# Expert choice of an encoder block: one list of 1040 per expert, or two half lists merged, with most rounds inside the out-projection

## The edit

Meta rows become tile 0 and the twelve full tiles follow. The prompt list of an expert is cut into two halves of 520, in partitions 0 to 15 and 32 to 47; the sample list of 528 goes to partitions 64 to 79. Eight of 17 rounds run over the two halves, four in each of two tile slots of the out-projection; the last nine run over all three lists after the last tile. Each half yields 130 in falling order; the second is reversed by a matmul with a flip matrix, and slot by slot the larger of the two is kept. The credit for the weight ring is given at the start, so SyncE asks for the first four pieces after its last tile store, and ScalarE splits them after the last out-projection.

```diff
+PART = (N_PROMPT + N_META) // 2
+LANES = 80
+ROUNDS_P = -(-CAP_P // 8)
+ROUNDS_S = -(-CAP_S // 8)
+EARLY = ROUNDS_P - ROUNDS_S
+
...
+        def c_tile(T):
+
+            return FULL if T == 0 else T - 1
+
+        def c_rows(T):
+            return TAIL if T == 0 else P
         w_in_v = w_in.rearrange("(k p) n -> p k n", p=P)
...
+            for T in range(2):
+                c_loads(T)
+            sp.dma_start(flip[:, :], flip_in).then_inc(flip_rows, 16)
+            for T in range(NT):
+                if T + 2 < NT:
+                    c_loads(T + 2)
+                c_stores(T)
+
+
+            sp.wait_ge(wo_lo_done, KD)
...
                 result_rows(e, 1)
 
             act.sem_inc(ye_a, 1)
+            act.wait_ge(o_ready, NT)
             for n in range(LEAD):
                 split_hi(0, n)
             xe_hi_part(0)
...
                             yT_done):
                 dve.sem_inc(started, CREDIT)
+            dve.sem_inc(lo_done, NRAW)
 
             dve.memset(half_neg[:, :], -0.5).then_inc(consts_dve, 1)
...
+            def best_eight(r, lanes):
+
+                own.settle(dve)
+                top = top_v[0:lanes, 8 * r:8 * r + 8]
+                own.mark(dve.max(top, aff[0:lanes, :]))
+                own.settle(dve)
+                own.mark(dve.max_index(top_i[0:lanes, 8 * r:8 * r + 8], top, aff[0:lanes, :]))
+                own.mark(dve.match_replace(aff[0:lanes, :], top, aff[0:lanes, :], -1.0))
+
+            def prompt_rows():
+
+                dve.wait_ge(affT_evac, 1 + PT + CREDIT)
+                own.mark(dve.tensor_copy(aff[0:N_EXP, 0:N_META], aff_all[:, N_REAL:N_REAL + N_META]))
+                own.mark(dve.tensor_copy(aff[0:N_EXP, N_META:PART], aff_all[:, 0:PART - N_META]))
+                own.mark(dve.tensor_copy(aff[32:32 + N_EXP, 0:PART], aff_all[:, PART - N_META:N_PROMPT]))
+
+            for T in range(2):
+                heads_scaled(T)
...
+            for T in range(NT):
+                h2_columns(T)
+                if T + 2 < NT:
+                    mix_lo(T + 2)
+                softmax_rows(T)
+                if T + 3 < NT:
+                    heads_scaled(T + 3)
+                if T == PT + 1:
+                    prompt_rows()
+                if PT + 1 <= T < NT - 2:
+                    first = (T - PT - 1) * EARLY // 2
+                    for r in range(first, first + EARLY // 2):
+                        best_eight(r, 48)
+                if T + 2 < NT:
+                    residual(T + 2)
 
 
 
             dve.wait_ge(affT_evac, NT + CREDIT)
...
+            own.mark(dve.tensor_copy(aff[64:64 + N_EXP, 0:N_META], aff_all[:, N_REAL + N_META:NTOK]))
+            own.mark(dve.tensor_copy(aff[64:64 + N_EXP, N_META:N_META + N_SAMPLE], aff_all[:, N_PROMPT:N_REAL]))
+            for r in range(EARLY, ROUNDS_P):
+                best_eight(r, LANES)
             own.settle(dve)
-            for r in range(-(-CAP_P // 8)):
-                top = top_v[:, 8 * r:8 * r + 8]
-                own.mark(dve.max(top, aff[:, :]))
-                own.settle(dve)
-                own.mark(dve.max_index(top_i[:, 8 * r:8 * r + 8], top, aff[:, :]))
-                own.mark(dve.match_replace(aff[:, :], top, aff[:, :], -1.0))
-                own.settle(dve)
-
-            own.mark(dve.tensor_copy(top_f[:, :], top_i[:, :]))
+
+            S0 = 8 * EARLY
+            own.mark(dve.tensor_copy(top_f[0:48, :], top_i[0:48, :]))
+            own.mark(dve.tensor_copy(top_f[64:LANES, S0:], top_i[64:LANES, S0:]))
             own.settle(dve)
...
+            parts = ((0, 0, CAP_P, -N_META, N_REAL, slots, 0), (32, 0, CAP_P, PART - N_META, None, rivals, 0),
+                     (64, S0, CAP_S, N_PROMPT - N_META, N_REAL + N_META, slots, CAP_P))
...
             dve.memset(mx0[:, 0, :], 0.0).then_inc(slots_ready, 1)
             dve.wait_ge(slotT_ready, 1)
-            for hh in range(2):
-                own.mark(dve.tensor_copy(idxT[:, hh, 0:N_EXP], ps[0:HS, hh * P:hh * P + N_EXP]))
-                own.mark(dve.tensor_copy(gateT[:, hh, 0:N_EXP], ps[0:HS, (2 + hh) * P:(2 + hh) * P + N_EXP]))
+            rest = CAP_P - HS
+            own.mark(dve.tensor_copy(rivalsT[:, 0, :, :], ps[0:HS, BANK:BANK + 2 * N_EXP].rearrange("p (n o) -> p n o", n=2)))
+            own.mark(dve.tensor_copy(rivalsT[0:rest, 1, :, :],
+                                     ps[0:rest, BANK + 2 * N_EXP:BANK + 4 * N_EXP].rearrange("p (n o) -> p n o", n=2)))
+            own.settle(dve)
+            dve.memset(mx0[:, 0, :], 0.0).then_inc(rivals_done, 1)
+            ours = ps[0:HS, 0:4 * N_EXP].rearrange("p (h n o) -> p h n o", h=2, n=2)
+            own.mark(dve.tensor_copy(gateT[:, :, :], ours[:, :, 1, :]))
+            own.mark(dve.tensor_copy(rowT[:, :, :], ours[:, :, 0, :]))
+            dve.wait_ge(rivals_ready, 1)
+            own.settle(dve)
+            theirs = ps[0:HS, 2 * BANK:2 * BANK + 4 * N_EXP].rearrange("p (h n o) -> p h n o", h=2, n=2)
+            own.mark(dve.tensor_tensor(wins[:, :, :], gateT[:, :, :], theirs[:, :, 1, :], ALU.is_ge))
+            own.mark(dve.tensor_tensor(rowT[:, :, :], rowT[:, :, :], theirs[:, :, 0, :], ALU.subtract))
+            own.settle(dve)
+            own.mark(dve.tensor_tensor(rowT[:, :, :], rowT[:, :, :], wins[:, :, :], ALU.mult))
+            own.mark(dve.tensor_tensor(gateT[:, :, :], gateT[:, :, :], theirs[:, :, 1, :], ALU.max))
+            own.settle(dve)
+            own.mark(dve.tensor_tensor(rowT[:, :, :], rowT[:, :, :], theirs[:, :, 0, :], ALU.add))
+            own.settle(dve)
+            own.mark(dve.tensor_copy(idxT[:, :, :], rowT[:, :, :]))
             own.settle(dve)
             dve.memset(mx0[:, 0, :], 0.0).then_inc(idx_ready, 1)
             own.flat()
...
-            dve.sem_inc(lo_done, NRAW)
...
+            pe.sem_inc(dn_ready, KD)
             pe.wait_ge(slots_ready, 1)
-            for n, src in enumerate((slot_r, slot_g)):
-                for hh in range(2):
-                    off = (2 * n + hh) * P
-                    ins = pe.transpose(ps[0:HS, off:off + N_EXP], src[:, hh * HS:(hh + 1) * HS], ident[0:N_EXP, 0:N_EXP])
+            pe.wait_ge(flip_rows, 16)
+            rest = CAP_P - HS
+            for hh, r0, m in ((0, rest, HS), (1, 0, rest)):
+                for n in range(2):
+                    off = BANK + (2 * hh + n) * N_EXP
+                    pe.transpose(ps[0:m, off:off + N_EXP], rivals[:, n, r0:r0 + m], ident[0:N_EXP, 0:N_EXP])
+            for hh in range(2):
+                for n in range(2):
+                    off = (2 * hh + n) * N_EXP
+                    ins = pe.transpose(ps[0:HS, off:off + N_EXP], slots[:, n, hh * HS:(hh + 1) * HS], ident[0:N_EXP, 0:N_EXP])
             ins.then_inc(slotT_ready, 1)
+            pe.wait_ge(rivals_done, 1)
+            for hh, rows in ((0, HS), (1, rest)):
+                off = 2 * BANK + 2 * hh * N_EXP
+                ins = pe.matmul(ps[0:HS, off:off + 2 * N_EXP], flip[0:rows, hh * HS:(hh + 1) * HS],
+                                rivalsT[0:rows, hh, :, :], start=True, stop=True)
+            ins.then_inc(rivals_ready, 1)
...
+        "flip": np.concatenate([np.eye(HS, dtype=np.float32)[::-1],
+                                np.eye(HS, HS, CAP_P - 2 * HS, dtype=np.float32)[::-1]], axis=1),
```

More of the change, by code:

```diff
@@ L128, in build @@
 def build(nc, x_all, w_in, w_out, w_router, w_gate, w_up, w_down, rpb, meta_bias, lambdas, vecs,
-          final_norm, rope, ident_in, pair_mask, y):
+          final_norm, rope, ident_in, flip_in, pair_mask, y):
     acc_d = nc.dram_tensor("residual_rows", (NTOK, D), f32, kind="Internal").ap()
@@ L249, in build @@
         aff_all = R("aff_all", [N_EXP, NTOK])
-        aff = R("aff", [48, N_PROMPT + N_META])
+        aff = R("aff", [LANES, N_SAMPLE + N_META])
         junk2 = R("junk2", [P, 2, D])
@@ L253, in build @@
         lg_a = R("lg_a", [P, 2, N_EXP])
[L254 to L259, removed]
+        top_v = R("top_v", [LANES, 8 * ROUNDS_P])
+        top_i = R("top_i", [LANES, 8 * ROUNDS_P], u32)
+        top_f = R("top_f", [LANES, 8 * ROUNDS_P])
+        top_m = R("top_m", [LANES, 8 * ROUNDS_P])
+        slots = R("slots", [N_EXP, 2, SLOTS])
+        rivals = R("rivals", [N_EXP, 2, CAP_P])
+        flip = R("flip", [HS, 2 * HS])
+        rivalsT = R("rivalsT", [HS, 2, 2, N_EXP])
+        wins = R("wins", [HS, 2, N_EXP])
+        rowT = R("rowT", [HS, 2, N_EXP])
         assert R.off <= after_w
@@ L331, in build @@
         slots_ready, slotT_ready, idx_ready = sem("slots_ready"), sem("slotT_ready"), sem("idx_ready")
+        flip_rows, rivals_done, rivals_ready = sem("flip_rows"), sem("rivals_done"), sem("rivals_ready")
         raw_in = [sem(f"raw_in{b}") for b in range(NRAW)]
@@ L617, in _, with c_loads, c_stores @@
                         sp.dma_start(mix_d[t * P:t * P + rows, col:col + P], mix[0:rows, g % MIXR, :]).then_inc(mix_out[g % MIXR], 16)
-            def c_loads(T, b, rows):
-                if not isinstance(T, int) or T >= 2:
```

(187 more changed lines are left out.)

4 lines of the change are left out of this document (removed).

## The program it belongs to

```python
affinity = jax.nn.softmax((hf @ w_router).astype(jnp.float32), axis=-1)
cap = EC_CAPACITY_FACTOR * n_tok // N_EXPERTS
gate, idx = lax.top_k(affinity.T, cap)
xe = hf[idx]
a = jnp.einsum('ecd,edf->ecf', xe, w_gate)
b = jnp.einsum('ecd,edf->ecf', xe, w_up)
ye = jnp.einsum('ecf,efd->ecd', jax.nn.silu(a) * b, w_down) * gate[..., None].astype(h.dtype)
out = jnp.zeros_like(hf).at[idx.reshape(-1)].add(ye.reshape(-1, D))
```

## The kernel as it stood

| what | us |
|---|---|
| time, median of 3 | 3298.07 |
| the profiled execution: its own time | 3294.05 |
| its span | 3292.2 |
| TensorE busy (share of the span) | 2999.3 (91%) |
| VectorE busy | 1901.7 (58%) |
| ScalarE busy | 1482.0 (45%) |
| idle time of VectorE before the residual add of the tile before the tail | 11.10 |
| last router column of the last tile copied to `aff_all` | 1297.32 to 1297.51 |
| first request for expert weights issued | 1366.77 |
| fourth weight piece split by ScalarE | 1383.63 to 1385.54 |

### Profiler output for the unedited kernel

How to read it: one execution, slowest core, us unless ns; L and a number is a source line. 1 busy time by engine, 2 the same in 40 slices (tenths; PEclk the granted TensorE clock), 3 DMA queues, 4 the chain that set the end, 5 groups by cost and what they waited for, 6 DMA issues and landing times.

```text
span 3292.2 us, 50201 instructions
## 1 busy us (share of the span) xinstructions
PE 2999.3 (91%) x19541; PEld 2802.1 (85%) x19541; DVE 1901.7 (58%) x2985; ACT 1482.0 (45%) x2506; POOL 168.6 (5%) x177
## 2 busy tenths in 40 slices
PE   3999999998987996199999999999999999999993
PEld 3988888776864785199999999999999999999993
DVE  5123235655656224776676667667666766766672
ACT  3233323333334221165565556556555655655562
POOL 1000000000001000001000100100000011011001
PEclk7999999999988897599999999999999999999996
DMA  4222221101011331377777777777777777777774
GB/s 142 75 71 68 70 68 32 36 27 31 23 61 42 104 126 51 109 233 225 235 239 228 235 225 242 227 234 237 228 235 228 239 231 230 239 227 235 230 226 169
DMA packets 637750, 528.05 MB, mean 160 GB/s; under 512 B 30742, under 2 KB 618550, under 8 KB 637538
## 3 DMA queue, kind: packets, MB, share of 16 engines
q1 hardware_dynamic: 629346, 499.38, 48.4%
q0 software_dynamic: 8192, 25.70, 3.8%
HBM read 472.28 MB, written 40.79 MB: 156 GB/s over the span
## 4 chain that ended last, share of the span: by engine, by line
PE 61%; issue 31%; DVE 3%; DMA 2%; POOL 1%; ACT 1%; SPq 1%; ACTq 0%; DVEq 0%; POOLq 0%
PE ps L1760 37%; PE ps L1761 17%; PE ps L1687 5%; DMA xt<-x_all_dram 1%; PE ps L1805 1%; DVE top_i L1328 1%; DVE top_v L1326 1%; DVE aff L1329 1%; PE ps L1754 1%; DMA raw<-w_up_dram 0%; PE ps L1705 0%; POOL rstd L1818 0%; DMA y_dram<-yo 0%; POOL rstd_d L1818 0%; DVE x L1268 0%
## 5 line engine op out<-in xcount | busy, mean ns | idle before, releaser
L1760 PE MATMUL ps<-xe,w_hi 128*128 128x392 f32 x4096 | 1195.2, 364 | 8.0 <-DVE xe L1371 8.0
L1761 PE MATMUL ps<-xe,w_lo 128*128 128x196 f32 x4096 | 1034.1, 252 | 0.0
L1358 DVE TENSOR_TENSOR w_lo<-raw,w_hi 128x2048 fp32r<-128x2048 f32 x384 | 875.7, 2284 | 11.6 <-ACT w_hi L683 11.6
L1761 PEld LDWEIGHTS ps<-xe,w_lo 128*128 128x128 f32 x4096 | 783.8, 191 | 0.0
L1760 PEld LDWEIGHTS ps<-xe,w_hi 128*128 128x128 f32 x4096 | 769.9, 188 | 8.3 <-DVE xe L1371 8.3
L683 ACT ACTIVATE w_hi<-raw 128x2048 fp32r<-128x2048 f32 x384 | 732.1, 1911 | 92.0 <-DMA raw<-w_gate_dram 75.3
L1760 PE MATMUL ps<-hid,w_hi 128*128 128x392 f32 x2048 | 609.4, 366 | 0.0
L1761 PE MATMUL ps<-hid,w_lo 128*128 128x196 f32 x2048 | 516.8, 252 | 0.0
L1761 PEld LDWEIGHTS ps<-hid,w_lo 128*128 128x128 f32 x2048 | 391.4, 191 | 0.0
L1760 PEld LDWEIGHTS ps<-hid,w_hi 128*128 128x128 f32 x2048 | 384.5, 188 | 0.0
L1391 DVE TENSOR_TENSOR gusum<-ps,part 128x392 f32<-128x392 f32 x256 | 145.1, 567 | 394.5 <-ACT part L683 394.5
(11 more groups left out here) (167 smaller groups left out, 3214.3 us busy)
## 6 DMA issues: line engine op xcount, KB each, us to landing
raw<-w_gate_dram SPq DMA_DIRECT2D x128, 1024.0 KB, 5.3
raw<-w_up_dram SPq DMA_DIRECT2D x128, 1024.0 KB, 5.2
raw<-w_down_dram SPq DMA_DIRECT2D x128, 1024.0 KB, 5.4
wqkv<-w_in_dram SPq DMA_DIRECT2D x24, 512.0 KB, 3.9
xt<-x_all_dram SPq DMA_DIRECT2D x12, 512.0 KB, 4.8
v_na<-v SPq DMA_DIRECT2D x64, 96.0 KB, 2.3
mixed_heads<-mix SPq DMA_DIRECT2D x96, 64.0 KB
mixs<-mixed_heads SPq DMA_DIRECT2D x12, 512.0 KB, 4.9
```

Source lines behind the costliest of these rows:

```text
L1358: dve.tensor_tensor(w_lo[:, n % NW, :], raw[:, n % NRAW, :], w_hi[:, n % NW, :].bitcast(f32), ALU.subtract).then_inc(lo_done, 1)
L1760: pe.matmul(out, w_hi[:, slot, cols], x.rearrange("p h n -> p (h n)"), start=first, stop=False)
L1761: return pe.matmul(out[:, 0:SLOTS], w_lo[:, slot, cols], x[:, 0, :], start=False, stop=last)
```

## A guess before measuring

VectorE alone was taken to set most of the time between last router column and first expert matmul. Terms 45 + 1 - 4 - 1.5 + 6.5 = 47 us saved gave 3251 us, range 3243 to 3263 at 8 in 10.

## Timing with the edit

The kernel now needs 1.5% less time.

The changed kernel took 3251.36 us (median of 4 runs, 3249.34 to 3252.48) against 3298.19 us (4 runs, 3295.13 to 3308.86): a ratio of 0.9852 with a 95% interval of 0.9829 to 0.9874. Its profiled execution took 3252.48 us over a span of 3250.7 us, the one of before 3294.05 us over 3292.2 us.

What follows compares the result with a forecast made beforehand.

Steps and rivals of the forecast that it cites:

- Halving the list: Choice on VectorE: a pass over 528 columns takes 0.70 us, a round 2.2; nine late rounds 20 us for 64.8, 45 saved.
- smaller copies: Copies into the lists for the choice: about 1 us more saved.
- Eight rounds are free: Out-projection tile slots: four rounds need 9.9 us with copies, 8.9 without, fit VectorE's 11.49 and 11.10 us idle, cost nothing.
- The merge: After the last round: second set of transposes, two flips and six dependent small operations add about 4 us.
- Order of the tiles: Last tile now 128 rows: its router chain about 2 us longer, partly given back by the short first tile; 1.5 net.
- The head of the expert stage: Before the first expert matmul: with weight pieces loaded and split during the choice, about 6.5 of 7.98 us waiting go.
- The gather: Between indices and gathered rows: 11.5 us after the indices, stays or gets a little shorter.
- The clock in the expert stage: Rounds overrun slots; expert stage, about 1900 us, runs at 3% lower clock, costing 57 us: 3308 us; slower 0.02.

## Looking back

### Why the prediction came out right, and the steps that were off

The main cause of the 46.8 us is the choice of the experts' rows, which stood alone on the path between the last router column and the expert stage. Counted from that column to the conversion of its indices after the last round it took 66.38 us before and 20.54 us after, 45.84 us less. Two things make it up. Rounds over 528 instead of 1040 columns take 2.21 us instead of 3.81: with the half lists but every round after the last tile the choice took 39.21 us, so 27.17 us are the width. Eight rounds and the three copies ahead of them in idle time of VectorE are the other 18.67 us: put back behind the last tile they took the kernel to 3271.76 us, against 3302.59 us of the kernel before on the same chip.

- **Halving the list.** A pass was priced at 0.70 us and a round at 2.2 by a slope of 1.05 ns per column between two different operations, one of 1040 and one of 256 columns. Measured: 0.70 us and 2.21, with 48 partitions, and 2.22 with 80; the slope of the round's own first pass is 1.05 ns too (1.24 to 0.70 us over 512 columns). The forecast of 45 us plus 1 for smaller copies met 45.84.
- **Eight rounds are free.** They were to need 9.9 and 8.9 us of gaps of 11.1 and 11.5. After them 1.59 and 2.80 us are left, and taking them out left the last residual add where it was within 0.04 us, counted from the start of the stage. Right.
- **The merge.** Forecast 4 us, measured 2.96 (5.67 instead of 2.71 us from conversion to indices): oversized by 1.
- **Order of the tiles.** Forecast a cost of 1.5 us net, measured 0.93; with the order changed alone 0.92 as well. But both parts of the sum were too small. The last router chain was to grow by 2 us and grew by 4.5 (10.85 to 15.34 us from the last residual add to the last router column), the short first tile was to give back 0.5 and gave 3.6, all of it by the fourth residual add (68.20 us after the stage's start with the order changed alone, 71.92 before). So the net was near by errors that cancel. The error in the chain is mostly the clock, as the rows below show.
- **The head of the expert stage.** Forecast 6.5 us, measured 6.35 (10.85 to 4.50 us from gathered rows to the first expert matmul). With only the weight requests put back behind the choice it was 10.89 us again. Right.
- **The gather.** It was to stay or get a little shorter. This step missed: it got 0.45 us longer (11.53 to 11.98), and 1.8 us longer in the kernel before with only its weight requests moved ahead. The four executions with late weights lie at 11.00 to 11.61 us. GpSimd's two issues take 2.24 and 1.66 us after the change and 1.22 and 0.97 with late weights, where VectorE is not subtracting to make the low parts of the weights beside them. With those subtractions of the changed kernel held back by 1.4 us the rows came 0.9 us sooner.
- **The clock in the expert stage.** The strongest way to a slower kernel was a granted clock 3% lower in that stage, a size that no row gave. It did not occur: from the first expert matmul to the end 1903.2 us before and 1902.5 after, with a granted clock of 1.00 from 1400 to 1800 us in both.

Timeline of TensorE after: the router of a tile in mid-stage, then the transposes and router of the last two tiles:

```profile
1122.04 1.96 PE L1754 MATMUL ps<-w_rt,h2T 128*128 128x16 f32 x16 [0.70 <-DVE h2T L1291]
...
1290.00 1.03 PE L1747 MATMUL ps<-ident,xn 128*128 128x128 f32 x8
1292.61 2.30 PE L1754 MATMUL ps<-w_rt,h2T 128*128 128x16 f32 x16 [1.57 <-DVE h2T L1291]
...
1296.87 1.94 PE L1747 MATMUL ps<-ident,xn 128*128 128x128 f32 x8 [0.45 <-ACT aff_all L701]
1300.13 3.60 PE L1754 MATMUL ps<-w_rt,h2T 128*128 128x16 f32 x16 [1.32 <-DVE h2T L1291]
```

The same of the kernel before, its last tile of 32 rows:

```profile
1293.31 1.03 PE L1699 MATMUL ps<-ident,xn 32*128 32x32 f32 x8 [0.40 <-issue]
1294.85 1.03 PE L1705 MATMUL ps<-w_rt,h2T 128*32 128x16 f32 x16 [0.52 <-DVE h2T L1274]
```

Busy time by stretch, three of after and one of before; behind POOL stand the granted clock, DMA share and GB/s:

```profile
1122.04:1124.00 1.96, 1.96 (x16) 1.86 (x16) 1.36 (x2) 1.96 (x3) 0.79 (x2) 1.00 0.74 178
1290.00:1294.00 4.00, 2.43 (x22) 2.19 (x20) 2.35 (x2) 1.45 (x3) 0.79 (x2) 1.00 0.32 131
1298.00:1302.00 4.00, 2.68 (x13) 2.28 (x11) 1.23 (x1) 0.00 (x0) 0.00 (x0) 0.50 1.07 378
...
1294.00:1298.00 4.00, 1.58 (x21) 1.21 (x19) 1.43 (x5) 0.55 (x3) 0.00 (x0) 0.50 0.02 4
```

The same eight transposes take 1.03 us and then 1.94, the same sixteen router matmuls 1.96 in mid-stage and 3.60 in the last tile. The 2.30 us between them is mixed: the granted clock is 1.00 until 1294.0 us and 0.50 from 1294.2 on. The out-projection had ended at 1290.2, TensorE was busy for only 2.43 of the next 4 us, and the clock went from 1.00 to 0.50, from 2.4 to 1.2 GHz. The Trainium skill, page "TensorE: Matmul & The Clock Gate", Part 1, names the same two levels, 1.2 GHz after idling and 2.4 GHz when busy; the trace agrees.

The kernel before had its last tile at 0.50 too. What the new order adds is 96 more rows at that level: 0.91 us in the transposes (1.94 after 1.03), 2.57 in the router (3.60 after 1.03) and 0.81 in VectorE's step between them (1.23 after 0.42), 4.29 of the 4.5 us. At 1.00, by rows of the changed kernel's first tile (1101.3 to 1105.0 us) and of full tiles, the transposes go from 0.68 us for 32 rows to 1.03 for 128 and the router from 0.68 to 1.96; with the same 0.81 the chain would have grown by an estimated 2.4 us, near the 2 of the forecast. The lower clock is the other 1.9 us.

The longer issue does not show whole in the gather. Its second issue ends 4.01 us after the indices before the change, 5.64 after it and 5.66 in the kernel before with early weights: 1.65 us of the 1.8 lost there. After the change 1.63 us are lost in the same way, but the rows land 6.34 us after that end instead of 7.52 before and 7.66 in that other kernel. What sets this landing was not tried and stays open. The prediction's 3251 us against 3251.36 measured owes something to chance: its sum of 47 us stands against 46.8 in the medians, but against 48.55 in the two profiled executions, counted from the start of the out-projection stage to the end, and that start alone moves by 10 us between executions.

### What to carry to other kernels

Where a serial selection loop stands alone between two stages that TensorE bounds, cut its width by putting parts of the list into idle partitions (the rounds did not get longer for it here, the merge cost 3 us), and run the rounds whose inputs are complete in the gaps in which their engine waits for another, priced gap by gap against the row that shows the idle time. Compare executions from a mark behind the code that both share, since what lies ahead of it may vary by more than a term of the sum. A small piece of work moved to the end of a pipelined stage is done after the busy engine has gone quiet: price it at the lower clock, not from its rows in mid-stage.

### What the runs showed of the hardware that was not expected

- GpSimd's issue of an indirect gather of 98 rows takes 1.22 and 0.97 us without, and 2.24 and 1.66 us beside, VectorE's subtraction of two SBUF tiles of 128x2048. With that subtraction started 0.26 us after the first issue, the first took 1.22 us and the second 1.89. The gather for the second expert shows it the other way round: in the kernel before, where that issue falls beside a subtraction (1382.86 to 1385.15 us), it takes 2.48 us, and after the change, where it does not, 0.98.

```profile
1383.53 2.48 POOL L1858 DMA_INDIRECT xg<-normed_rows,idx_gather  x1 [0.87 <-POOL idx_gather L1853]
```

- The Trainium skill, page "SBUF — State Buffer", section "Who interferes with whom", states that a VectorE instruction with two SBUF inputs contends with a GpSimd instruction that reads SBUF. The trace agrees as far as the issue reads its indices there. The same section infers that such a subtraction leaves the generation of descriptors alone, since it takes only the read interface; the issue still grew by 1.0 and 0.7 us here, and whether in reading or in generating, no run here shows.
- A round over 80 partitions costs as much as one over 48: 2.22 against 2.21 us.
- Sixteen router matmuls of a full tile took 1.96 us at a granted clock of 1.00 and 3.60 at 0.50, less than double; eight transposes 1.03 and 1.94. For a tile of 32 rows both took 0.68 and 1.03.
